# Down projection three row blocks behind the up products, its last two row blocks by output halves

### What does this kernel compute?

```python
    x = x + merged @ w_out
    hf = rmsnorm(x, ffn_norm_g)
    up = causal_dwconv(hf @ w_up, conv_f_w)        # width 3; w_up: 1024 x 5632
    g, val = jnp.split(up, 2, axis=-1)             # 2816 each: 22 row blocks of 128
    return x + (jax.nn.silu(g) * val) @ w_down     # w_down: 2816 x 1024
```

### What does the change do?

The down matmuls are issued three row blocks behind the up products instead of two. The function `down` is built of `down_half`, one half of the output columns of one row block. After the last up product, row block 19 is issued whole; blocks 20 and 21 come in the order 20 first half, 21 first half, 20 second half, 21 second half.

```diff
-DOWN_LAG = 2
+DOWN_LAG = 3
...
-            def down(r):
+            def down_half(r, half):
 
                 d = r // 2
                 pe.wait_ge(*split_wait(SVV_UNITS + d))
                 pe.wait_ge(act_lo_done, r + 1)
-                for half in range(2):
-                    first = d % SPLIT * 2 * BLOCK + r % 2 * D + half * 512
-                    cols = slice(first, first + 512)
-                    for part, (a, w) in enumerate(((act_hi, split_hi), (act_hi, split_lo), (act_lo, split_hi))):
-                        mm = pe.matmul(bank(4 + half, 512), a[:, r, :], w[:, cols], start=r == 0 and part == 0,
-                                       stop=r == FF_TILES - 1 and part == 2)
-                    if r == FF_TILES - 1:
-                        mm.then_inc(down_done, 1)
-                if r < FF_TILES - 1:
-                    mm.then_inc(down_used, 1)
+                first = d % SPLIT * 2 * BLOCK + r % 2 * D + half * 512
+                cols = slice(first, first + 512)
+                for part, (a, w) in enumerate(((act_hi, split_hi), (act_hi, split_lo), (act_lo, split_hi))):
+                    mm = pe.matmul(bank(4 + half, 512), a[:, r, :], w[:, cols], start=r == 0 and part == 0,
+                                   stop=r == FF_TILES - 1 and part == 2)
+                return mm
+
+            def down(r):
+                down_half(r, 0)
+                down_half(r, 1).then_inc(down_used, 1)
...
-            for r in range(FF_TILES - DOWN_LAG, FF_TILES):
+            for r in range(FF_TILES - DOWN_LAG, FF_TILES - 2):
                 down(r)
+            for half in range(2):
+                down_half(FF_TILES - 2, half)
+                down_half(FF_TILES - 1, half).then_inc(down_done, 1)
```

### Where does the old version spend its time?

The page is one execution under the profiler, slowest core; times in us unless marked ns, Lnnn a source line. Parts: engine busy times, 40 slices in busy tenths (PEclk is TensorE's granted clock), DMA queues, the critical chain, the costliest instruction groups (busy, mean ns, idle before and its releaser), DMA issues.

```text
span 273.3 us, 5092 instructions; the slowest of 8 cores (270.1 to 273.5 us)
## 1 busy us (share of the span) xinstructions
PE 257.9 (94%) x2052; PEld 248.4 (91%) x2052; DVE 155.7 (57%) x392; ACT 80.0 (29%) x137; POOL 11.6 (4%) x25
## 2 busy tenths in 40 slices
PE   0699999889999999999999999999999999999994
PEld 0499999889999999899999999999999999999992
DVE  0647426394213761142123248888888888888883
ACT  1327530531410442111111164341234133214310
POOL 1000000511200000000000210000000000000000
PEclk9999999979999999999999999999999999999999
DMA  6999999899987698778999999999999999993002
GB/s 118 350 308 324 315 345 317 278 302 346 300 246 247 192 277 243 252 232 273 296 320 325 335 320 325 309 316 337 323 327 340 322 293 338 330 329 144 0 0 77
DMA packets 18438, 74.95 MB, mean 274 GB/s; under 512 B 1392, under 2 KB 1648, under 8 KB 18160
## 3 DMA queue, kind: packets, MB, share of 16 engines
q1 hardware_dynamic: 18416, 74.64, 85.4%
HBM read 74.11 MB, written 0.52 MB: 273 GB/s over the span
## 4 chain that ended last, share of the span: by engine, by line
PE 82%; DMA 11%; DVE 3%; POOL 2%; ACT 1%; issue 1%; SPq 0%; DVEq 0%; POOLq 0%
PE psum L776 63%; PE psum L921 10%; DMA ring<-in_w_svv 8%; PE psum L828 6%; DMA ring<-in_w_kq 3%; POOL split_lo L384 2%; PE psum L858 1%; DVE split_lo L531 1%; ACT split_hi L424 1%; DVE scratch L763 0%; PE psum L842 0%; PE psum L870 0%; PE psum L788 0%; DVE scratch L596 0%; DVE scratch L595 0%
## 5 line engine op out<-in xcount | busy, mean ns | idle before, releaser
L776 PEld LDWEIGHTS psum<-scratch,ring 128*128 128x128 f32 x704 | 81.9, 190 | 1.7
L776 PE MATMUL psum<-scratch,ring 128*128 128x130 f32 x704 | 82.2, 274 | 0.0
L776 PE MATMUL psum<-h,ring 128*128 128x130 f32 (+1 forms) x640 | 76.0, 275 | 0.3 <-issue 0.3
L776 PEld LDWEIGHTS psum<-h,ring 128*128 128x128 f32 x640 | 73.8, 191 | 0.5 <-issue 0.4
L531 DVE TENSOR_TENSOR split_lo<-ring,split_hi 128x2048 fp32r<-128x2048 f32 (+1 forms) x13 | 29.2, 2256 | 4.5 <-ACT split_hi L424 4.5
L424 ACT ACTIVATE split_hi<-ring 128x2048 fp32r<-128x2048 f32 (+1 forms) x14 | 25.6, 1838 | 5.6 <-DMA ring<-in_w_svv 5.6
L430 ACT ACTIVATE scratch<-psum,const_sb 128x130 f32<-128x130 f32 x24 | 8.7, 368 | 53.9 <-PE psum L776 53.9
L701 DVE TENSOR_TENSOR scratch<-psum,scratch 128x130 f32<-128x130 f32 x16 | 4.7, 294 | 31.7 <-PE psum L776 31.3
L776 PE MATMUL psum<-ring 128*128 128x130 f32 (+1 forms) x80 | 13.7, 338 | 9.5 <-DMA ring<-in_w_kq 9.5
L514 ACT ACTIVATE parts_hi<-scratch 128x128 fp32r<-128x128 f32 x22 | 6.8, 310 | 52.4 <-DVE scratch L755 52.4
L776 PEld LDWEIGHTS psum<-ring 128*128 128x128 f32 x80 | 12.2, 215 | 10.7 <-DMA ring<-in_w_kq 9.5
(11 more groups left out here) (125 smaller groups left out, 258.8 us busy)
## 6 DMA issues: line engine op xcount, KB each, us to landing
ring<-in_w_up SPq DMA_DIRECT2D x22, 1024.0 KB, 11.2
ring<-in_w_down SPq DMA_DIRECT2D x11, 1024.0 KB, 12.6
ring<-in_w_a SPq DMA_DIRECT2D x6, 1024.0 KB, 18.3
ring<-in_w_ga SPq DMA_DIRECT2D x8, 768.0 KB, 19.8
ring<-in_w_gc SPq DMA_DIRECT2D x8, 768.0 KB, 6.0
ring<-in_w_gb SPq DMA_DIRECT2D x8, 768.0 KB, 5.3
ring<-in_w_out SPq DMA_DIRECT2D x4, 1024.0 KB, 8.4
ring<-in_w_u SPq DMA_DIRECT2D x2, 1024.0 KB, 15.4
```

The costliest lines, as they stand in the source:

```text
L776: mm = pe.matmul(bank(z % 4, width), ring[:, n % RING, at + k * P:at + (k + 1) * P], moving[:, k, first:first + width], start=k == 0, stop ...
```

### How fast was the old version?

| | |
|---|---|
| time, median of 3 | 275.75 us (275.01 to 276.0) |
| the profiled execution | 275.83 us, span 273.3 us |
| spans of the cores | 270.1 to 273.5 us |
| PE busy (TensorE matmuls) | 257.9 us, 94% |
| DVE busy (VectorE) | 155.7 us, 57% |
| ACT busy (ScalarE) | 80.0 us, 29% |

### Faster or slower?

About level: a run takes 0.46% less time than it did.

| | before | after |
|---|---|---|
| median of 22 executions | 276.59 us | 275.31 us |
| ratio to the kernel before | | 0.9954, 95% interval 0.9932 to 0.9977 |
| the profiled execution | 275.83 us | 277.09 us |
| spans of its cores | 270.1 to 273.5 us | 269.9 to 275.0 us |

The account below looks back on a forecast made before the run. TensorE was taken to bound the kernel where the change acts; closing its 0.63 us wait ahead of down block 21 would end it 0.6 us earlier, 275.75 - 0.6 = 275.15 us. Predicted 275.1 us, range 274.3 to 275.9.

Parts of the forecast that it names:

- TensorE bounds the part: Feed-forward up products and down matmuls: 3.58 and 1.39 us per row block, back to back; gain limited to TensorE's idle time.
- The idle time is a single gap of 0.63 us: Between down blocks 20 and 21 TensorE loses 0.86 - 0.23 = 0.63 us waiting for VectorE's low part of block 21.
- The forecast sum for TensorE: At the end of the down matmuls: TensorE ends at 269.35 instead of 269.97, 0.6 us earlier.
- The up products come 1.39 us earlier and VectorE follows: From row block 3 on, up products come 1.39 us earlier; VectorE's row block 21 moves from 264.76 to 263.4.
- it could go faster than TensorE's 9.94 us for two: VectorE needs 9.26 us for two row blocks, so it could reach row block 21 at 261.9.
- Had VectorE stayed where it was: Slower case: block 21 ready still at 268.58, three halves behind it, 0.7 us more, 276.45 us; slower by over 0.5%: 0.06.
- TensorE reaches the last block just when it is ready: First matmul needing block 21 could start at about 267.19; TensorE gets there at 267.26, so no wait remains.
- The output transfers follow unchanged: After the last down matmul: transfers keep their length, so the 0.6 us saving carries through to 275.15 us.

### Why was the prediction right?

It forecast 0.6 us less, 275.1 us in a range of 274.3 to 275.9; the measured median is 275.31 us, and the kernel is 0.46% faster (interval 0.23% to 0.68%). That the time came within 0.2 us is in part luck: the forecast started from 275.75 us, the median of three executions, and the median of 22 is 276.59, while the timed gain is 1.3 us and not 0.6; the two differences, 0.8 and 0.7 us, cancel. The mechanism does not rest on this luck, as the traces show it step by step. The main cause of the measured outcome is the wait of TensorE ahead of the last down block. The matmuls of row block 21 waited 0.63 us for VectorE's low part of that block in the kernel before. This wait is gone, and TensorE takes 107.64 us instead of 108.34 from the summing matmul (a single one, L788, among the first up products) to the start of the last down matmul, within 0.03 us on all cores.

- TensorE bounds the part, so the change can gain no more than its idle time. Right. TensorE runs 3.58 us of up products and 1.39 us of down matmuls for each row block in both kernels, and a lag of four blocks brought nothing over three: 107.64 us both times.
- The idle time is a single gap of 0.63 us. Right, but sized 0.08 us too small. The first matmul after the wait is followed by the next 0.31 us later (268.58 to 268.89 on core 7) instead of 0.23; without the wait it is 0.25 us (266.28 to 266.53 in the changed kernel). So the wait cost 0.63 + 0.08 = 0.71 us, of which 0.02 stay, and 0.70 was measured. The forecast sum for TensorE, 0.62 us, is short by that.
- The up products come 1.39 us earlier and VectorE follows. Right for the last row blocks, where it counts: VectorE began the low part of the last block 106.66 us after the summing matmul before and 105.27 after, 1.39 us earlier. It does not follow along the whole stage: up to row block 11 it starts each block within 0.02 us of the same time in both kernels, at its own pace of 9.26 us for two row blocks, and gains its lead only between blocks 12 and 17 (core 7). That it could go faster than TensorE's 9.94 us for two, as the forecast argued, is what made the lead possible. This was the step on which the sign hung. Had VectorE stayed where it was, the order of halves would have made the kernel slower: with that order alone VectorE still began at 106.66 us, TensorE waited 1.33 us, and the last matmul started 0.70 us later than before (the time was 0.13% longer, with an interval from 0.09% shorter to 0.35% longer).
- TensorE reaches the last block just when it is ready, with a margin of 0.07 us. Right, the trace shows 0.06 us, and the weight load of that matmul does start late, at 266.19 us and not with the matmul at 266.05, covered by that matmul. The lag alone has a margin of 0.76 us, since it puts three whole down blocks ahead of the last one, 4.28 us (261.80 to 266.08 on core 1), where the changed kernel has two and a half, 3.58 us (262.70 to 266.28 on core 7), and the last block was ready 3.52 us after the first of these matmuls (262.70 to 266.22).
- The output transfers follow unchanged. As far as the traces can tell, yes: from the last matmul to the end it takes 3.63 to 3.90 us before, 3.54 to 4.04 after, and 3.60 to 3.77 with the lag alone, which keeps the order of the output halves. The last addition ends 1.11 to 1.13 us after the start of the last matmul in either order. Whether the order of the halves gives 0.1 us behind it, in the transfers, stays open; it is below the spread.

The timed gain, 1.27 us (0.63 to 1.88), is larger than the 0.70 us of the trace, but its interval holds it. A second timing of the same kernel gave 0.88 us (0.17 to 1.60), and the median spans of cores with a granted clock of 1.000 differ by 0.9 us. No cause of the rest is shown, and the spread can hold it: the time is that of the slowest of eight cores, whose first 160 us vary by more than the gain (the summing matmul started between 158.1 and 161.5 us in one execution of the kernel before).

Of the two parts of the change, one does the work. With the lag of three alone the kernel took 0.9951 of the time before (0.9921 to 0.9981), and its last matmul started at the same 107.64 us as with both; timed side by side, twelve executions each, the medians were 274.87 us with the lag alone and 274.84 us with both. The order of halves is at best without effect beside it, and spends nearly all of the margin.

The Trainium skill, "Perfetto Trace Analysis", Optimization Strategy, advises to look for the gaps on the most-contended engine, find the instruction that ends the wait, and make the dependency start sooner or complete faster. The trace agrees: the one gap had one releaser, and starting it 1.39 us sooner closed it. The Trainium skill, "TensorE: Matmul & The Clock Gate", Back-to-back issue gap, gives N/2.4 + 2.5 ns for an isolated gap at full clock, 216 ns for 512 columns, and about 131 ns in a sustained stream. The down matmuls here, a stream at a granted clock of 1.00, follow one another 232 ns apart (1.39 us for six): a little above the first figure, and the second is not borne out.

### What carries over to other kernels?

When an engine is full, reordering can return only its waits: measure the gap first, and expect no more than the gap and the restart behind it. A consumer that lags a producer needs as much work behind the last producer as the chain between them takes; beyond that a longer lag buys nothing. Splitting the last blocks to reach the output earlier takes work from in front of the wait, so it needs the longer lag first, and it is worth trying each of two such parts alone.

### What did the runs show of the hardware that was not expected?

- The wait of TensorE cost more than its length. In the kernel before, the second matmul after the wait started 0.31 us behind the first, and all later ones 0.23; with the order of halves alone it was 0.31 us as well (269.04 to 269.35). The same 0.31 us stands at each change from up products to down matmuls, where the first down matmul had not waited (262.07 and 262.38 us on core 0 of the changed kernel). There it is no loss that can be seen: a lag of four has one such change fewer than a lag of three, and the last matmul comes at the same time.
- The time from the last matmul to the end of the span differs by 0.1 to 0.5 us between cores and executions with the same instructions, 3.54 to 4.04 us in one execution. A change of 0.1 us there cannot be seen.
